# Mixture of experts: rows and results issued by ScalarE's queue, weights by SyncE's

## What was changed

The loads of rows and the stores of results are issued by ScalarE, each store right after the two copies that fill its buffer, each load of rows ahead of the next Silu. SyncE issues the weights alone.

```diff
     def load_rows(self, n):
-        self.c.sp.dma_start(self.XB[n % 3][:], self.XS[ds(self.blocks[n] * ROWS, P), :]).then_inc(*self.c.xb_in[n % 3].up())
+        self.c.a.dma_start(self.XB[n % 3][:], self.XS[ds(self.blocks[n] * ROWS, P), :]).then_inc(*self.c.xb_in[n % 3].up())
...
     def sync(self, s):
         c, sp = self.c, self.c.sp
-        sp.wait_ge(c.scattered, self.scattered)
-        for n in range(3):
-            self.load_rows(n)
         for n in range(self.n):
-            if n + 3 < self.n:
-                sp.wait_ge(s.turned, n + 1)
-                self.load_rows(n + 3)
             if n + 2 < self.n:
                 sp.wait_ge(s.up_summed, n + 1)
...
-            sp.wait_ge(s.y_copied, 2 * n + 2)
-            sp.dma_start(self.YS[ds(self.blocks[n] * ROWS, P), :], self.YB[n % 2][:]).then_inc(s.y_stored[n % 2], 16)
...
                 a.activation(self.YB[n % 2][:, col * BANK:(col + 1) * BANK], c.PS[5 + col][:],
                              ACT.Copy).then_inc(s.y_copied, 1)
-
+            a.wait_ge(s.y_copied, 2 * n + 2)
+            a.dma_start(self.YS[ds(self.blocks[n] * ROWS, P), :], self.YB[n % 2][:]).then_inc(s.y_stored[n % 2], 16)
+
+        a.wait_ge(c.scattered, self.scattered)
+        for n in range(3):
+            self.load_rows(n)
         for n in range(self.n):
+            if n + 3 < self.n:
+                a.wait_ge(s.turned, n + 1)
+                self.load_rows(n + 3)
             a.wait_ge(s.up_summed, n + 1)
```

## The program it belongs to

```python
def hierarchical_moe(h, w_rg, b_rg, w_re, b_re, w_gate, w_up, w_down):
    ...
    xs = jnp.concatenate([t, jnp.zeros((1, D), t.dtype)], axis=0)[slot_tok].reshape(n_blk, MOE_BLOCK, D)

    def expert_block(args):
        xb, e = args
        hid = jax.nn.silu(xb @ w_gate[e]) * (xb @ w_up[e])
        return hid @ w_down[e]

    ys = lax.map(expert_block, (xs, blk_e)).reshape(P, D)
    ys = ys * slot_gate[:, None].astype(ys.dtype)
    out = jax.ops.segment_sum(ys, slot_tok, num_segments=N + 1)[:N]
```

## Baseline

| | |
|---|---|
| median of three runs | 7425.61 us |
| the profiled execution, its own time | 7420.15 us |
| its span in the trace | 7418.4 us |
| TensorE busy | 5752.0 us (78%) |
| ScalarE busy | 1201.1 us (16%) |
| the expert stage of the first layer | 878 to 1270 us of the span |
| the expert stage of the second layer | 2274 to 2662 us |
| in both: mean DMA share, bandwidth | 0.72, 288 GB/s and 0.73, 289 GB/s |
| granted TensorE clock in both | 0.88 |

### One profiled run, no edit

One profiled execution on the slowest core, in us unless ns is written; L12 is line 12 of the kernel. 1 busy time (PEld: TensorE's weight loads), 2 busy tenths in 40 slices (PEclk: granted clock), 3 DMA queues, 4 the chain that ended last, 5 costly groups with the idle time before them and its releaser, 6 DMA issues. The chain is left out here.

```text
span 7418.4 us, 54996 instructions
## 1 busy us (share of the span) xinstructions
PE 5752.0 (78%) x20581; PEld 3234.0 (44%) x20581; DVE 2622.8 (35%) x5578; ACT 1201.1 (16%) x2352; POOL 591.8 (8%) x607
## 2 busy tenths in 40 slices
PE   6957586687666866989867777777788967899998
PEld 2433232333332322545336565566544545554443
DVE  0053111102511111000016666666624876444333
ACT  0042000102300010000013333333300123100000
POOL 0000000000000000000001111111100011112111
PEclk9968688897778887999977777777779988999999
DMA  5112376221126735221210000000034356997775
GB/s 176 68 38 71 138 313 276 82 97 46 55 93 249 302 137 191 84 101 64 96 29 18 20 20 20 20 18 20 14 119 101 94 152 186 265 253 263 280 281 195
DMA packets 448602, 936.14 MB, mean 126 GB/s; under 512 B 58193, under 2 KB 231249, under 8 KB 426065
## 3 DMA queue, kind: packets, MB, share of 16 engines
q1 hardware_dynamic: 382274, 769.03, 30.7%
q0 software_dynamic: 41472, 151.01, 6.0%
q10 hardware_dynamic: 24592, 12.58, 0.6%
HBM read 881.13 MB, written 152.06 MB: 139 GB/s over the span
## 5 line engine op out<-in xcount | busy, mean ns | idle before, releaser
L293 PE MATMUL PS<-HT,W 128*128 128x512 f32 x1792 | 798.1, 606 | 95.7 <-PEq L109 95.7
L2668 PE MATMUL PS<-HT,UT 128*128 128x384 f32 x2048 | 686.1, 496 | 13.2 <-DVE UT L2800 13.2
L2700 PE MATMUL PS<-W,room 128*128 128x512 f32 x1536 | 661.1, 593 | 3.3 <-DVE room L2881 3.3
L293 PEld LDWEIGHTS PS<-HT,W 128*128 128x128 f32 x1792 | 347.9, 195 | 527.1 <-issue 525.6
L315 DVE COPY stage<-PS 128x512 f32<-128x512 f32 (+1 forms) x102 | 63.5, 622 | 1389.5 <-PE PS L293 955.6
L2668 PEld LDWEIGHTS PS<-HT,UT 128*128 128x128 f32 x2048 | 397.6, 196 | 287.7 <-issue 20.9
L1128 PE MATMUL PS<-W,XT 128*64 128x512 f32 x1536 | 402.0, 683 | 145.3 <-issue 145.3
L2700 PEld LDWEIGHTS PS<-W,room 128*128 128x128 f32 x1536 | 292.4, 190 | 371.9 <-issue 371.9
L290 PE MATMUL PS<-W,HT 128*128 128x512 f32 x896 | 393.3, 602 | 35.1 <-PEq L109 35.1
L230 PE MATMUL PS<-ident,xn 128*128 128x128 f32 x240 | 50.5, 378 | 321.4 <-DVE xn L215 321.4
L326 ACT ACTIVATE stage<-PS 128x512 f32<-128x512 f32 x102 | 70.8, 695 | 1393.0 <-PE PS L293 953.4
(11 more groups left out here) (495 smaller groups left out, 8874.9 us busy)
## 6 DMA issues: line engine op xcount, KB each, us to landing
W<-in_w_exp_gate SPq DMA_DIRECT2D x96, 1024.0 KB
W<-in_w_exp_up SPq DMA_DIRECT2D x96, 1024.0 KB
WD<-in_w_exp_down SPq DMA_DIRECT2D x96, 1024.0 KB
W<-in_w_in SPq DMA_DIRECT2D x42, 2048.0 KB
W<-in_expert_u SPq DMA_DIRECT2D x512, 128.0 KB, 8.3
W<-in_expert_v SPq DMA_DIRECT2D x32, 2048.0 KB, 9.1
XB<-XS SPq DMA_DIRECT2D x48, 512.0 KB, 11.9
YS<-YB SPq DMA_DIRECT2D x48, 512.0 KB, 11.4
```

What stands on the lines that cost most here:

```text
L293: t = pe.matmul(ps, c.W[n][:, d, m * P:(m + 1) * P], h[:, d, 0:width], start=(d == 0), stop=(d == ND - 1))
L2668: t = pe.matmul(c.PS[e % 2][:, 0:self.DENSE], self.UT[e % self.AHEAD][:, d, :], c.HT[:, d, P:S], start=(d == 0), stop=(d == ND - 1))
L2700: t = pe.matmul(c.PS[2 * tt + col][:], self.GE[n % 3][:, q, (tt - 1) * P:tt * P], self.V[n % 2][:, q, col * BANK:(col + 1) * BANK], start= ...
```

## On the chip

New time over old: 0.9958, so close to no change.

| | before | after |
|---|---|---|
| median | 7427.87 us (9 runs, 7419.54 to 7437.01) | 7399.51 us (9 runs, 7377.47 to 7410.20) |
| profiled execution, its own time | 7420.15 us | 7410.20 us |
| its span | 7418.4 us | 7408.5 us |
| first to last gate and up product, first layer | 368.0 us | 354.8 us |
| the same, second layer | 372.7 us | 358.3 us |

The ratio is 0.9958, 95% interval 0.9950 to 0.9967: 28 us faster. The two stages became 13.3 and 14.4 us shorter, together the whole of it. The profiled execution of after is the slowest of its nine; outside the stages it lost some 18 us, at unchanged code (granted clock 0.80 in place of 0.81 between the two stages), so the spans alone show only 10 us.

A forecast was written before the change was run, and what follows sets the result against it. The prediction took each group's weight transfers up to the second W, plus a latency, to bound the expert stages. A gain of 0.4 us a group, 14 x 0.4 = 5 us, led to 7420 us, range 7403 to 7435.

The forecast's parts named there:

- most likely no change: Whole kernel: a time within 0.2% of before, chance 0.62; faster by over 0.2% had 0.28, slower 0.10.
- What bounds the stage: Expert stage of both layers: each group's period is twelve 1 MiB transfers up to the second W plus a 16 us latency.
- The waits it named: TensorE, before the gate and up products of a group's two real blocks: waits of 5.32 and 5.68 us for W.
- The first pair into idle DMA time: Head of each burst: the pair goes some 2 us earlier, saving 0.86 us of issues and up to 2.6 us of transfer.
- The step that failed: Third pair, on its own queue beside the second W: can delay W by up to 2.6 us, leaving 0.4 us gain a group.
- The start of the burst and the hidden issues: Each group: the burst starts when the old one did; ScalarE's two issues per block hide in its idle time between activations.

## Looking back

### Why the prediction was wrong

The prediction said 7420 us (7403 to 7435), most likely no change. The measured medians are 7427.87 and 7399.51 us, 28 us faster, outside the range.

**Main cause.** A group of three blocks is a latency, then a burst of weight transfers at full DMA rate, and TensorE waits in it for W, the gate and up weights, of each of the two real blocks. Three pairs of a result store and a row load, 1 MiB each, go out in a group: the first stood at the head of the burst, the second goes out within it, the third while the second W is under way. ScalarE now issues the first some 3 us before SyncE issues the weights, when the DMA engines are idle. With that one pair held back on ScalarE's queue until the weights were under way, and all else as changed, the kernel took 7427.61 us against 7424.60 before the change, and the burst was 34.53 us in place of 31.97: the entire gain hangs on when that pair is issued. With all transfers on SyncE's queue, the pairs behind the weights and the rows loaded a block earlier, it took 7377.96 us: no second queue is needed.

**What bounds the stage: right, its sum short.** The prediction had a latency of 16 us and then twelve transfers of 1 MiB up to the second W, in 14 groups. Twelve take 30.9 us at 407 GB/s, 47 us with the latency; the period was 50.0 us, as the burst took 34.05 us from its first issue. The waits it named are those that shrank: the idle time before the gate and up product fell from 145.3 to 124.4 us and its busy time from 402.0 to 395.3 us, together the 27.6 us by which the stages became shorter.

**The first pair into idle DMA time: right,** up to 2.6 us forecast for 1 MiB, 2.56 us measured by holding it back (of which some 0.45 us belongs to the third pair, more of which then came ahead of W).

**The step that failed: "it shares the engines with that W ... and can delay it by up to the same 2.6 us. The burst still carries twelve units."** Of the third pair, issued while the second W was under way, I took nearly all to be served ahead of the W's end, which left 0.4 us of gain a group, 14 times (5.6 us, written as 5). In the trace it is not served at all for the first 3.4 us after its issue, while 1.33 MB of SyncE's queue move, and only then half and half. On average 0.37 of its 1.05 MB stood ahead of W, 0.9 us at 407 GB/s. With this pair all but left out in one layer, the period there was 47.55 us against 47.83 in the other and 48.14 in the same layer of the change: not 2.6 us but 0.3 to 0.6, which single periods, scattering by over a microsecond, don't tell from nothing. By the bytes the term was 2.6 - 0.9 = 1.7 us a group, not 0.4; measured from the first issue of the burst (0.86 us before W in the kernel before), 34.05 fell to 31.97 us, 2.1 us.

The Trainium skill, in "DMA: Bandwidth & Descriptors", section "Queues, rings and completion order", says that each DMA engine serves its queue rows in turn, a packet at a time. By that rule alone the third pair would share from its issue, as I had assumed. The trace agrees once both are served (0.47 and 0.44 MB in 2.2 us), and shows a delay of 3.4 us before that, of which 0.8 us passes with idle engines too. What the rest waits for is not shown.

**The start of the burst and the hidden issues: missed by 0.66 us.** The prediction let the burst start when the old one did and took the issues on ScalarE for hidden. SyncE no longer issues the pair (0.86 us). But ScalarE now issues just as SyncE skips the overflow block's down weights, two skipped loads with their register reads, and this took 2.30 us in place of 1.61 (means of 16 cases each). The stretch from the second product's end to the issue of the next W became only 0.2 us shorter, so the burst starts 0.66 us later than the old one did. With the pair held back the skipped loads took 1.60 to 1.62 us again in 13 of 16 cases and 1.94 to 1.95 in three, with all transfers on SyncE 1.64 on average, and with the pair cut to one row each at its place on ScalarE's queue 1.61 to 1.62 in six of eight. That such time counts in full was seen by adding 1.16 us of tiny issues: the stretch grew by 1.24 us and 28 us of gain became 10.

**Left out: the clock.** The product that waits for a group's second W (the second product) shrank from 9.38 to 8.59 us, a third of what a group gained, while the first grew from 9.16 to 9.35. At the full clock such a product takes 7.09 us. After a wait for W its first matmuls mostly run at half rate (1.2 of 2.4 GHz), here in a window of before:

```profile
1024.70:1028.00 3.30, 3.22 (x8) 1.13 (x10) 0.00 (x0) 0.00 (x0) 0.00 (x0) 0.50 1.02 340
```

In the change two of the 14 second products stayed at the full clock and took 7.09 us, after waits of 2.19 and 3.46 us; before none did. But a longer wait does not always cost more: one of 7.40 us was followed by a product of 8.42 us, and the first product's wait fell from 5.3 to 4.1 us while it grew. So why the second product gained is not shown.

**The sum.** A group gained 2.1 us in the burst and 0.8 us in the second product and gave back 0.66 us at the start of the burst: 50.00 fell to 47.79 us, 2.2 us. Of these the prediction had 0.4 us, all of it from the pairs.

The same page of the Trainium skill, section "Issuing engines are not separate DMA queues", says that issuing from several engines saves only the sequencer's issue time. The traces agree in that the rate did not rise: 419 GB/s while both queues were served, 407 to 432 with all on one. In the change the issue time was even given back. But the moment of issue moved as well, and that was worth more (2.56 us a group) than the issue time (0.86 us).

### What to carry to other kernels

Count the bytes that stand ahead of each wait, queue by queue and moment by moment. Here 1 MiB issued into a stretch where the DMA engines idle cost nothing that could be told, and near its full 2.6 us within the burst, on either queue. Before giving it another queue, try another place in the same one, but check what its reader does next: moved behind the weights, the rows held up the same product from behind (7436.31 us against 7423.73 before the change) until they were loaded a block earlier.

### What the hardware showed that was not expected

- A transfer on an idle queue, issued while the other queue had a backlog, got its first byte 2.9 to 3.6 us after the issue for the third pair and 3.9 to 4.3 us for the second, and 0.8 us after it when the engines were idle (14 groups).
- When ScalarE issued a pair of whole 512 KB transfers at about the same moment, SyncE's two skipped loads took 2.30 in place of 1.61 us, and in one case an issue of ScalarE 1.59 in place of 0.44 us. With transfers of one row in their place it was 1.61 to 1.62 us in six of eight cases and 1.94 in two, so it is not the issue as such that costs. Which shared part is busy was not tried.
